# Which engine makes the one-hot masks of the first dense chunk of PEER

## The chip, the cores and the metric

The kernel runs on one core of one Trainium2 chip, as a single launch, all data in float32. The metric is the device time of the launch in microseconds (us). The kernel before was timed three times: 2476.5 us median, 2471.58 to 2482.26. A measurement of it can tell a change of about 0.5% (12 us) from none.

## The reference, cut to what matters

One layer of a transformer-like backbone works on 128 context tokens and 512 latent tokens. Its last part, the PEER mixer, is the one that the change touches. For each chunk of 128 tokens it does this:

```python
q = (x @ w_q).reshape(PEER_CHUNK, PEER_HEADS, 2, PK_HALF)
s = jnp.einsum('chpd,hpnd->chpn', q, sub_keys)
st, it = lax.top_k(s, PEER_TOPK)                     # 16 best of 128, per half key
cand = st[:, :, 0, :, None] + st[:, :, 1, None, :]   # 256 pairs
best, pos = lax.top_k(cand, PEER_TOPK)
eidx = take_along_axis(it0 * N_KEYS + it1, pos)      # 8 heads x 16 = 128 experts per token
g = jax.nn.softmax(best)
act = jax.nn.gelu(jnp.einsum('chkd,cd->chk', u_tab[eidx], x))
return jnp.einsum('chk,chkd->cd', g * act, v_tab[eidx])
```

There are 16384 experts, and each has a row of 1024 numbers in the table u and one in v. An expert's number is `key0 * 128 + key1`. Every token asks for 128 rows of u and 128 of v. There are five chunks: one of context tokens (0) and four of latent tokens (called C1, C1 + 1, C3 and C4 in the code).

## The kernel before, in words

**Rows by gather.** GpSimd issues one indirect DMA for each "turn" (lines 2205 to 2219). A turn fetches the k-th expert row of u or v for all 128 tokens of a chunk, 512 KB. The turns have a fixed order, `turns`, made from `steps` (lines 305 to 320), and land in a ring of buffers whose open slots change by step (`open_slots`, line 332). A slot is filled again only when its reader has signalled (`row_used`, line 2218), and GpSimd issues strictly in order.

**Who reads the rows.** Rows of u go to VectorE: `rows` (line 1590) forms one dot product per turn (line 1602). Rows of v of the context chunk are, in the step looked at here, read by TensorE: `weighted_rows` (line 1053) multiplies a row by a diagonal matrix of weights and adds it up in two PSUM banks (4 matmuls of 512 columns in the records, line 1063). ScalarE makes the diagonal (`diags`, line 1363).

**The dense chunks.** For the chunks C1 and C1 + 1 (`DENSE`) v isn't gathered. Instead a dense 128 x 16384 matrix of weights is built and multiplied with the whole table v later (line 1108). The matrix is built token by token: for a token, TensorE multiplies a one-hot matrix of key1 with a one-hot matrix of key0, the latter scaled by the weights of the 128 experts. Both have the 128 experts on the partitions and the 128 key numbers in the columns. Four tokens form a group (`BUILD = 4`), so that a chunk has `BUILDS = 32` groups of 2 x 4 one-hot tiles of 128 x 128. Two buffers `hots[0]` (in `work`) and `hots[1]` (in `h2_all`) serve even and odd groups in turn.

**One group of the first dense chunk, engine by engine.** The group m, counted from 0, goes like this:

- ScalarE (lines 1423 to 1428) first makes the diagonals that are due (`diags`), then runs `scale_hots`, then `move_weights`. Where m is in `SCALAR_HOTS`, `scale_hots` makes the one-hots itself: 8 ACTIVATEs Square(id - column), one for each 128 x 128 tile, and one Relu(1 - 2 * square) over all 1024 columns. Where m isn't in it, it waits for VectorE (`hot_ready`, line 1391). In both cases it then scales the four tiles of key0 (line 1394) and signals `hot_scaled`. `move_weights` waits for TensorE's products of the same group (`w_full`) and copies them in two ACTIVATEs, one to `dense_w` in `big`, one to a stage in `h_all` that SyncE stores to DRAM for each four groups.
- TensorE (lines 1088 to 1090) first adds the context v rows that are due (`weighted_rows`), then waits for `hot_scaled` and makes the products (`weights`, line 1075; 8 records of line 1083).
- VectorE (lines 2136 to 2147) works off its u rows of chunk C1 + 1 up to the turn `hots_at[m]`, calls `one_hots(0, m)`, which returns at once for m in `SCALAR_HOTS` and otherwise makes all 8 tiles in one comparison of 1024 columns (line 2092), and between these it routes further chunks (top 16, pairs, ids: lines 1754 to 1778).

The step has 164 turns: 128 of u for chunk C1 + 1 and 36 of v for the context chunk, so that about five turns and one v row fall to each group. After the 32 groups all three engines meet: VectorE's `step_end(C1 + 1)` needs a Square and a Tanh of ScalarE (`gelu_dots`, line 1430), and ScalarE comes to these after its last group. Then the second dense chunk is built in the same way; there VectorE makes all one-hots and ScalarE scales them (lines 1432 to 1437), as before and after the change.

In the profile the tiles have these names: `work<-vcols,attn` is a Square of even groups, `work<-work,iota` the Relu, `h_all<-attn,vcols` VectorE's one-hots of odd groups, `work<-work,attn` and `h_all<-h_all,attn` the scaling of even and odd groups, `big<-bank` and `h_all<-bank` the two copies of `move_weights`, `work<-ident,gw` a diagonal. All of ScalarE's have line 1135, that of the helper `run`.

Of the kernel before, what the change touches and what calls it, by code (L numbers as in the profile page):

```python
# [36 lines left out]
def hybrid_step(nc, ins, outs, ada_scratch):  # L37
# [255 lines left out]
    BUILDS = SLOTS // BUILD  # L293
# [3 lines left out]
    ALONE = 24  # L297


    SCALAR_HOTS = range(0, BUILDS, 2)  # L300


    FRONT, BESIDE, V0_FIRST, V0_NEXT = 48, 32, 12, 36
# [62 lines left out]
    with ExitStack() as ctx:  # L366
# [753 lines left out]
        def _(act):  # L1120
# [254 lines left out]
            def scale_hots(i, m):  # L1375

                b, weight = BUILDS * i + m, ids_T[DENSE[i]][1]
                if m == 0:
                    act.wait_ge(ids_ready, i + 1)
                if i == 0 and m in SCALAR_HOTS:  # L1380
                    if b >= 2:
# [8 lines left out]
                else:  # L1390
                    act.wait_ge(hot_ready, b + 1 - len([n for n in SCALAR_HOTS if n <= b]))
                for t in range(BUILD):
# [66 lines left out]
        def _(dve):  # L1459
# [620 lines left out]
            def one_hots(i, m):  # L2080

                if i == 0 and m in SCALAR_HOTS:
                    return
                b = BUILDS * i + m
                both = ids_T[DENSE[i]][0].rearrange("p (s t) -> p s t", s=2)
                shape = [P, 2, BUILD, P]
                if m == (0 if i or 0 not in SCALAR_HOTS else 1):
                    dve.wait_ge(x_ready, 2 * len(DENSE))
# [184 lines left out]
```

## Time and profile before

| what | value |
|---|---|
| median of three runs | 2476.5 us (2471.58 to 2482.26) |
| profiled execution | 2483.76 us, span 2482.0 us |
| busy share of the span: TensorE, VectorE, ScalarE, GpSimd | 70%, 76%, 20%, 43% |
| DMA, mean over the span | 304 GB/s |
| first dense chunk's groups | 1288.6 to 1532.7 us |
| second dense chunk's groups | 1537 to 1612 us |
| product with the table v | 1612 to about 2085 us |

The busy shares are averages over stages that have different limits. The change acts in one of them, the 244 us of the first dense chunk, and it is that stretch that has to be read. "Clock" in the views is the TensorE clock that was granted as a share of full speed (2.4 GHz; 0.5 is 1.2 GHz).

### The profile page before, as it was taken

To read this page: it belongs to the slowest core of one execution; us is meant where nothing else is said; L and a number is where in the kernel's file an instruction comes from. 1 tells how busy PE (TensorE), PEld (TensorE's weight loads), DVE (VectorE), ACT (ScalarE), POOL (GpSimd) and SP (SyncE) were. 2 spreads that over 40 slices of the span, in tenths; PEclk is the share of its full clock that TensorE was granted. 3 is DMA by queue.
4 is the path that set the end of the run, shared out by engine and by line. 5 is a ranking of instruction groups with operands and counts; after the bars stand their busy time and mean duration, and the time that the engine had idled before them with its cause. 6 is when DMAs were issued, how large, how long until landed. Compare 5 with 4: busy or idle time off the path is not lost.

```text
span 2482.0 us, 21809 instructions
## 1 busy us (share of the span) xinstructions
PE 1733.5 (70%) x6720; PEld 1074.7 (43%) x6720; DVE 1879.7 (76%) x3982; ACT 500.6 (20%) x1271; POOL 1059.8 (43%) x1028
## 2 busy tenths in 40 slices
PE   5788879999789998913326646699999995000376
PEld 4777734544474484510013323566566663000122
DVE  3642879766894668896989978888788968988844
ACT  2631136400141001100015545700000000000011
POOL 0000001156333524436636665344344466777664
PEclk8899989999899999965557777899999997555688
DMA  9797724489655958659969998599999999999996
GB/s 344 239 324 254 226 97 136 136 295 361 207 179 193 349 180 287 253 203 358 353 221 366 369 348 313 188 350 411 414 406 414 411 411 411 409 372 334 392 373 263
DMA packets 290091, 753.71 MB, mean 304 GB/s; under 512 B 21800, under 2 KB 133176, under 8 KB 288440
## 3 DMA queue, kind: packets, MB, share of 16 engines
q0 software_dynamic: 147456, 536.94, 58.0%
q1 hardware_dynamic: 142520, 215.39, 24.6%
q8 instruction: 54, 0.88, 0.1%
q14 instruction: 61, 0.50, 0.1%
HBM read 740.93 MB, written 11.31 MB: 303 GB/s over the span
## 4 chain that ended last, share of the span: by engine, by line
DVE 35%; PE 23%; DMA 16%; issue 10%; ACT 5%; POOL 4%; PEld 2%; another core or an unknown queue 2%; SPq 1%; DVEq 0%; PEldq 0%; POOLq 0%; ACTq 0%
PE bank L831 6%; PE bank L1063 6%; PE pair L831 4%; ACT work L1135 4%; DMA work<-in_peer_u_dram,eidx 3%; DVE attn L1602 3%; DVE big L1602 3%; DVE big L1614 3%; DMA h_all<-in_peer_u_dram,eidx 3%; PE bank L1015 3%; DMA big<-in_peer_u_dram,eidx 3%; PE bank L1083 2%; DVE work L1602 2%; DMA big<-in_peer_v_dram,eidx 2%
## 5 line engine op out<-in xcount | busy, mean ns | idle before, releaser
L1063 PE MATMUL bank<-big,work 128*128 128x512 f32 x176 | 109.2, 764 | 388.7 <-issue 277.3
L831 PE MATMUL bank<-big 128*128 128x512 f32 (+1 forms) x1120 | 342.4, 465 | 33.2 <-DVEq L1470 19.5
L2194 POOL DMA_INDIRECT h_all<-in_peer_u_dram,eidx x109 | 122.0, 1120 | 527.7 <-DVEq L2063 323.4
L831 PE MATMUL pair<-big 128*128 128x128 f32 (+1 forms) x1216 | 334.0, 431 | 10.5 <-issue 9.1
L1108 PE MATMUL bank<-h_all,big 128*128 128x512 f32 x608 | 268.1, 597 | 6.0 <-DMA h_all<-in_peer_v_dram 6.0
L831 PEld LDWEIGHTS bank<-big 128*128 128x128 f32 x1120 | 184.2, 202 | 185.0 <-issue 179.5
L831 PEld LDWEIGHTS pair<-big 128*128 128x128 f32 x1216 | 186.2, 195 | 144.3 <-issue 142.0
L2194 POOL DMA_INDIRECT attn<-in_peer_u_dram,eidx x166 | 165.6, 997 | 178.5 <-DVE dots L1602 105.3
L1063 PEld LDWEIGHTS bank<-big,work 128*128 128x128 f32 x176 | 39.2, 236 | 444.6 <-issue 425.7
L1602 DVE CUSTOM_DVE_ANT_0 attn<-attn,pair 128x1024 f32<-128x1024 f32 x166 | 199.5, 1219 | 35.0 <-DMA attn<-in_peer_u_dram,eidx 26.7
L1108 PEld LDWEIGHTS bank<-h_all,big 128*128 128x128 f32 x608 | 180.5, 297 | 89.4 <-DMA h_all<-in_peer_v_dram 7.2
L2194 POOL DMA_INDIRECT ring_more<-in_peer_u_dram,eidx x119 | 125.6, 1056 | 186.1 <-DVE dots L1576 87.3
L2194 POOL DMA_INDIRECT big<-in_peer_u_dram,eidx x139 | 135.7, 976 | 114.7 <-DVE dots L1602 52.8
L1602 DVE CUSTOM_DVE_ANT_0 big<-big,pair 128x1024 f32<-128x1024 f32 x139 | 163.4, 1218 | 8.0 <-DMA big<-in_peer_u_dram,eidx 4.7
L2194 POOL DMA_INDIRECT work<-in_peer_u_dram,eidx x107 | 107.2, 1002 | 105.9 <-DVE dots L1602 56.9
L1602 DVE CUSTOM_DVE_ANT_0 work<-work,pair 128x1024 f32<-128x1024 f32 x107 | 128.1, 1218 | 16.0 <-DMA work<-in_peer_u_dram,eidx 9.7
L2194 POOL DMA_INDIRECT attn<-in_peer_v_dram,eidx x88 | 93.8, 1066 | 99.6 <-DVE gf_row L1614 52.9
L2194 POOL DMA_INDIRECT big<-in_peer_v_dram,eidx x97 | 95.1, 980 | 51.1 <-issue 24.7
L1576 DVE CUSTOM_DVE_ANT_0 h_all<-h_all 128x1024 f32<-128x1024 f32 x78 | 94.4, 1227 | 29.6 <-DMA h_all<-in_peer_u_dram,eidx 19.7
L2194 POOL DMA_INDIRECT work<-in_peer_v_dram,eidx x87 | 93.4, 1074 | 33.4 <-issue 20.4
L1108 PE MATMUL bank<-gf_row,big 128*128 128x512 f32 x208 | 97.0, 610 | 12.9 <-DMA gf_row<-in_peer_v_dram 12.8
L2194 POOL DMA_INDIRECT ring_more<-in_peer_v_dram,eidx x77 | 82.6, 1073 | 50.9 <-issue 19.7
(319 smaller groups left out, 3114.4 us busy)
## 6 DMA issues: line engine op xcount, KB each, us to landing
big<-in_w_in_dram SPq DMA_DIRECT2D x44, 1024.0 KB, 10.2
h_all<-in_peer_v_dram SPq DMA_DIRECT2D x76, 512.0 KB
big<-in_w_ada_dram SPq DMA_DIRECT2D x24, 1024.0 KB, 10.3
big<-in_peer_w_q_dram SPq DMA_DIRECT2D x16, 1024.0 KB, 5.3
gf_row<-in_peer_v_dram SPq DMA_DIRECT2D x26, 512.0 KB
work<-in_peer_v_dram SPq DMA_DIRECT2D x26, 512.0 KB
big<-in_w_rnn_o_dram SPq DMA_DIRECT2D x8, 1024.0 KB, 6.9
big<-in_w_attn_o_dram SPq DMA_DIRECT2D x8, 1024.0 KB, 8.4
```

The source lines that it names most:

```text
L831: last = nc.tensor.matmul(u[:, 0:n], w[:, k, col:col + P], src[:, k, 0:n], start=(k == 0), stop=(k == KD - 1))
L1015: last = nc.tensor.matmul(u[:, 0:TC], mixT[:, k, t * P:(t + 1) * P], w[:, k, :], start=(k == 0), stop=(k == KD - 1))
L1063: last = nc.tensor.matmul(psum[i][:, :], diag[:, (n - 1) % DIAGS, :], ring[r][:, i * 512:(i + 1) * 512], start=(k == first_by_tensor[c]), ...
L1083: last = nc.tensor.matmul(psum[2 + b % 2][:, t * P:(t + 1) * P], hot_b[at], hot_a[at], start=True, stop=True)
L1108: last = nc.tensor.matmul(psum[2 * (c % 2) + h][:, :], dense_w[c][:, q % 2, :, n % QI], v_tile[r][:, h * 512:(h + 1) * 512], start=(n == 0 ...
L1135: return nc.scalar.activation(out, in_, func, **kw)
L1576: V.tensor_tensor_reduce(ring0[r], ring0[r], h2_all[:, 0, :], 1.0, 0.0, ALU.mult, ALU.add, dots[:, s_:s_ + 1]).then_inc(slot0_used, 1)
L1602: V.tensor_tensor_reduce(ring[r], ring[r], x_at[c][:, :], 1.0, 0.0, ALU.mult, ALU.add, dots[:, k:k + 1]).then_inc(row_used["vector"], 1)
L1614: V.scalar_tensor_tensor(a_, ring[r], gw[:, c, k:k + 1], a_, ALU.mult, ALU.add)\
L2194: g.indirect_dma_start(dst, None, ins["peer_" + table][0], bass.IndirectOffsetOnAxis(ap=eidx[:, c, k:k + 1], axis=0)).then_inc(landed, 16)
```

## The change

One line. The set of groups for which ScalarE makes the one-hots held every second one, and now holds all 32.

```diff
-    SCALAR_HOTS = range(0, BUILDS, 2)
+    SCALAR_HOTS = range(BUILDS)
```

What follows from it in the code: in `scale_hots` the 16 odd groups of the first dense chunk take the first branch, so that ScalarE runs 8 Squares and a Relu for each (line 1387 and line 1389), behind a wait for `w_full` of the group that used the buffer before. In `one_hots` VectorE returns at once for all groups of this chunk. The wait of the second dense chunk on `hot_ready` counts from fewer signals (line 1391). In line 2087 the special case for m = 1 no longer comes up, and for the second dense chunk it is m = 0, as before. Nothing changes in the order of the turns, in the ring or in what TensorE computes.

## Rows read from the trace of the kernel before

**Rows 1.** Busy time by stretch: window, length, engines' busy (instructions), clock, DMA share, GB/s.
```profile
1288.50:1532.70 244.20, 140.93 (x393) 77.36 (x393) 216.69 (x503) 126.78 (x374) 151.53 (x154) 0.72 0.93 350
1532.70:1612.00 79.30, 50.23 (x267) 41.12 (x267) 65.19 (x91) 58.58 (x198) 30.54 (x23) 0.85 0.61 197
...
1700.00:1800.00 100.00, 93.95 (x214) 63.04 (x213) 74.59 (x189) 1.59 (x2) 45.01 (x49) 0.97 1.02 413
```

**Rows 2.** Waits of ScalarE, then VectorE, 1288 to 1533 (1537): total us, times, longest.
```profile
ACT big L1135 <- PE bank L1083: 59.1, 21, 4.4
ACT big L1135 <- remote: 39.4, 5, 13.7
...
ACT h_all L1135 <- DVE h_all L2092: 0.5, 1, 0.5
...
DVE gel L1627 <- ACT gel L1135: 1.4, 1, 1.4
```

**Rows 3.** ScalarE in order of time, a pair of groups: start us, us, what.
```profile
1302.07 0.38 ACT L1135 ACTIVATE big<-bank 128x256 f32<-128x256 f32 x1 [4.30 <-PE bank L1083]
...
1302.90 2.44 ACT L1135 ACTIVATE work<-vcols,attn 128x128 f32<-128x128 f32 x8
1305.37 1.15 ACT L1135 ACTIVATE work<-work,iota 128x1024 f32<-128x1024 f32 x1
1306.56 1.28 ACT L1135 ACTIVATE work<-work,attn 128x128 f32<-128x128 f32 x4
1309.38 0.38 ACT L1135 ACTIVATE big<-bank 128x256 f32<-128x256 f32 x1 [1.54 <-issue]
...
1310.21 1.27 ACT L1135 ACTIVATE h_all<-h_all,attn 128x128 f32<-128x128 f32 x4
1315.75 0.38 ACT L1135 ACTIVATE big<-bank 128x256 f32<-128x256 f32 x1 [4.27 <-PE bank L1083]
```

**Rows 4.** TensorE in order of time, the same pair of groups.
```profile
1307.88 1.46 PE L1083 MATMUL bank<-work 128*128 128x128 f32 x8 [2.84 <-ACT work L1135]
1310.38 3.78 PE L1063 MATMUL bank<-work 128*128 128x512 f32 x4 [1.03 <-issue]
1313.95 1.76 PE L1083 MATMUL bank<-h_all 128*128 128x128 f32 x8
```

**Rows 5.** Instructions grouped by form, 1288.5 to 1532.7: count, busy us, mean ns, idle before.
```profile
L1135 ACT ACTIVATE work<-vcols,attn 128x128 f32<-128x128 f32 x128 | 39.0, 393 | 0.0
...
L1135 ACT ACTIVATE work<-work,iota 128x1024 f32<-128x1024 f32 x16 | 18.4, 1148 | 0.5
...
L2092 DVE TENSOR_TENSOR h_all<-attn,vcols 128x1024 f32<-128x1024 f32 x16 | 19.5, 1222 | 0.2 <-PE bank L1083 0.2
```

**Rows 6.** ScalarE in order of time: the stage's first Squares, and what follows its last group.
```profile
1288.56 2.44 ACT L1135 ACTIVATE work<-vcols,attn 128x128 f32<-128x128 f32 x8
...
1532.74 0.30 ACT L1135 ACTIVATE gel<-dots 128x128 f32<-128x128 f32 x1
```

**Rows 7.** ScalarE in order of time: the two longest of five waits named remote.
```profile
1435.12 0.38 ACT L1135 ACTIVATE big<-bank 128x256 f32<-128x256 f32 x1 [11.12 <-remote]
...
1492.30 0.38 ACT L1135 ACTIVATE big<-bank 128x256 f32<-128x256 f32 x1 [13.70 <-remote]
```

**Rows 8.** TensorE in order of time: the products that these two copies waited for.
```profile
1424.05 2.07 PE L1083 MATMUL bank<-work 128*128 128x128 f32 x8 [1.03 <-ACT work L1135]
...
1479.32 1.05 PE L1083 MATMUL bank<-h_all 128*128 128x128 f32 x8
```

**Rows 9.** TensorE in order of time: products of an even group at either clock.
```profile
1498.12 1.16 PE L1083 MATMUL bank<-work 128*128 128x128 f32 x8 [1.34 <-ACT work L1135]
...
1510.44 2.08 PE L1083 MATMUL bank<-work 128*128 128x128 f32 x8 [2.83 <-issue]
```

**Rows 10.** Busy time by stretch: an even group, then an odd group (columns as in rows 1).
```profile
1302.07:1309.38 7.31, 3.44 (x12) 1.84 (x12) 7.23 (x17) 5.70 (x17) 5.50 (x6) 0.95 0.88 286
1309.38:1315.75 6.37, 5.34 (x12) 3.07 (x12) 6.24 (x21) 2.10 (x7) 2.90 (x4) 0.53 1.00 392
```

## The prediction

> **What bounds the kernel now.** I read the busy time by stretch first, because the change acts in one stage only. In the 244.2 us of the first dense chunk [rows 1] VectorE is busy for 216.7 us (89%), ScalarE for 126.8 (52%), TensorE for 140.9 and the DMA engines for 93%. By these shares VectorE is the engine to relieve, and ScalarE has 117 us to spare. Shares don't say what ends a wait, so the second view is that of the waits [rows 2]. ScalarE waited 59.1 us for TensorE's products, 39.4 us for something that the view calls remote, and 0.5 us for VectorE's one-hots. At the stage's end it is VectorE that waits 1.4 us for ScalarE. So VectorE is full, but hardly late.
>
> The third view is the order of time on ScalarE and TensorE over one pair of groups [rows 3, 4]; the reader is to see a closed loop. ScalarE copies group 1 out at 1302.07, makes a diagonal, runs 8 Squares (to 1305.34), the Relu (to 1306.52) and four scalings (to 1307.84). TensorE starts its products 0.04 us later, at 1307.88, and ScalarE copies them out at 1309.38, 0.04 us after their end at 1309.34. The even group took 7.31 us, all of it a chain ScalarE, TensorE, ScalarE. The odd group after it is another chain: ScalarE is done with its scalings at 1311.48, but TensorE is still adding a context v row (1310.38 to 1314.16) and makes its products behind it, so ScalarE stands idle for 4.27 us and copies at 1315.75: 6.37 us. Each engine does its part in program order, so nothing overlaps the next group. This loop sets the pace of the stage. VectorE and GpSimd keep step with it, since GpSimd fetches in order and a slot with a v row comes free when TensorE has read it.
>
> **What the change removes.** 16 comparisons of 1222 ns on VectorE, 19.5 us [rows 5]. VectorE waits for ScalarE at the end of the stage already [rows 2], so nearly all of this turns into more idle time. Of what it frees, ScalarE's direct wait of 0.5 us is certain; I count it at nothing, since the odd groups' times below contain it. The `hot_ready` wait of the odd groups goes too; what is late next there is either the v row on TensorE or ScalarE's own new work.
>
> **What it adds.** 16 times 8 Squares and a Relu on ScalarE. Busy time alone would be 39.0 + 18.4 = 57.4 us [rows 5]; in order of time one set takes 1306.56 - 1302.90 = 3.66 us [rows 3], as the Squares overlap a little, so 16 x 3.66 = 58.6 us. Part of this lies beside the v row on TensorE. In the odd group of [rows 3, 4] the scalings begin at 1310.21. With 3.66 us ahead of them they end at 1310.21 + 3.66 + 1.27 = 1315.14, against 1314.16 for the end of the v row. So they are last by about 1 us, TensorE starts its products then, and the group has the shape and the length of an even one. The 4.27 us of idle time are the cover, and they hold all but this 1 us. In groups in which the v row runs at the full clock the cover is smaller and more shows.
>
> **The sum by group length.** The stage runs from the first Square at 1288.56 to 1532.74, where ScalarE turns to the GELU [rows 6]; the last copy and diagonals take its last 1.1 us, so that 32 groups take 243.1 us. Five remote waits are in that. Each loss is the copy's start less the end of the products it waited for: 1435.12 - 1426.12 = 9.0 and 1492.30 - 1480.37 = 11.9 for the two longest [rows 7, 8], and 4.9, 2.1 and 2.5 for the others in the same view, 30.4 us together. 212.7 us are left for 32 undisturbed groups, 6.65 us each. If every group is like the even one of 7.31 us, 32 take 233.9 us: +21.2. The even length isn't fixed: its chain contains the products, 1.46 us in the pair shown, 1.16 at best and 2.08 at worst elsewhere [rows 4, 9]. That makes 7.01 to 7.93 us and +11.6 to +41.1 us for the stage. The granted clock was 0.95 in the even group and 0.53 in the odd one [rows 10], so TensorE will meet both levels again. It now stands idle for longer in every odd group, which speaks for the low level rather than the high one; the groups at the end of the stage have 2.08. I take 7.38 us, a little above the pair: 236.2 - 212.7 = +23 us.
>
> A term of unknown sign are the remote waits. The trace doesn't say what they wait for. From below: they go with the full DMA queues (DMA share 0.93 in the stage [rows 1]), the slower pace thins these out, and all 30.4 us go. From above: they come with the number of instructions that ScalarE runs (374 now, 144 more), 39% more of them: +12 us. The nearest rows are the waits themselves [rows 7], and I leave them as they are, at 0.
>
> The Trainium skill has a rule on what this new work costs beyond its columns, in "VectorE: DVE Perf Modes", section "The TRN2 errata": a fixed latency per instruction for operands in SBUF, to be paid by each small tile, so that it advises tiles of 512 elements or more. That speaks against this change, which puts 8 instructions of 128 columns in the place of one of 1024. The trace agrees in kind: 8 Squares take 2.44 us, the Relu of as many columns 1.15 us [rows 3]. The sum above goes by the rows.
>
> **After the stage.** Nothing gives it back. The second dense chunk starts when ScalarE is through, and 1532.7 to 1612 isn't touched by the change. From 1612 on the product with the table v keeps TensorE at 94% and the DMA engines at 1.02 [rows 1]; its bytes are fixed and its gathers wait for ring slots, so the delay of its start moves the end by as much. The profiled execution took 2483.76 us, 7.3 us over the median of the runs; it would go to 2483.8 + 23 = 2507, and the median from 2476.5 to 2499.5 us, which I forecast as 2499.
>
> **The rivals.**
>
> *The loss is cancelled by the remote waits.* If most of the 30.4 us go with the thinner DMA queues, 23 - 25 = -2 leaves 2475 us. For it: in the two longest waits GpSimd went on issuing while the others stood. Against it: nothing shows that the queue is the cause. To get under 2464 the stage would also need the short group length of 7.01.
>
> *VectorE sets the pace after all.* It was busy for 89% of the stage and for nearly all of both groups of the pair, 7.23 of 7.31 us and 6.24 of 6.37 [rows 10]. If its u rows are what keeps the slots and so the v rows back, the 19.5 us off its path shorten the stage, to 2476.5 - 19.5 = 2457 us. It decides when the v rows, not the scalings, start TensorE's products. Against it: ScalarE waited only 0.5 us for VectorE, and TensorE's products started 0.04 us after the scalings in the even group.
>
> *The remote waits grow.* With 39% more instructions on ScalarE, or with one such wait more of the longer kind (9.0 to 11.9 us), and the low clock in most groups (+35): 2476.5 + 35 + 12 = 2523 us. The Trainium skill holds that instruction fetch isn't a price here: "Runtime: NRT & Kernel Launch", section "Instruction fetch mechanics", has the sequencer fetch blocks of 256 instructions ahead, mostly hidden. No row here shows whether the remote waits are such fetches; by that page the growth would be nothing.
>
> *The change doesn't do what it says.* The branch in `scale_hots` asks for chunk and m only, so I see no way, and give it nothing.
>
> **How the numbers follow.** Forecast, loop slower by 11 to 41 us with the remote waits about as they are: 0.69. Cancelled by these waits: 0.12. VectorE sets the pace: 0.06. Waits grow: 0.13. The range runs from 2481, which takes in the best group length with some of the waits gone, to 2518, the worst group length. About 0.5% (12 us) is what a measurement can tell from no change. Slower by more than that takes the growing waits and nearly all of the forecast (its lowest corner, +11.6, is left out): 0.80. Within it: the rest of the forecast and most of the cancelled case, 0.14. Faster: VectorE's case, 0.06.
>
> **What would show it.** Right: a stage of about 267 us between the first Square and the GELU; odd groups of 7.0 to 7.9 us, 0.04 us between the last scaling and the products in odd groups as well; ScalarE's wait for the products down from 59.1 us to about 25; VectorE waiting for ScalarE at the GELU for far more than 1.4 us, or standing idle ahead of that for rows; DMA share in the stage under 0.9; the stretches behind it as long as before. The group length failed if undisturbed odd groups take under 7 us. The forecast as a whole fails if the remote waits fall below 15 us or grow above 55, or if the stretch from the stage's end to the kernel's end isn't the 950 us of now.

## The result, and the profile after

The changed kernel takes 2494.7 us (median of 10 runs, 2490.94 to 2508.16), the kernel before 2481.35 us on the same chips (10 runs, 2471.58 to 2486.87). The ratio is 1.0063, with a 95% interval of 1.0045 to 1.0081: 0.6% slower, 13.4 us. The forecast was slower by 23 us (2499). The sign, the place and the mechanism held; the size was too large by some 10 us. That 2494.7 lies only 4 us from 2499 is in part luck: the kernel before came out 4.9 us above the 2476.5 that the forecast started from.

The busy time by stretch of the changed kernel answers [rows 1]. Columns are window, length, then busy us (instructions) of PE, PEld, DVE, ACT and POOL, granted clock, DMA share and GB/s.

```profile
1285.10:1542.90 257.80, 155.86 (x393) 72.98 (x393) 200.36 (x487) 183.78 (x518) 146.12 (x154) 0.69 0.90 332
1542.90:1620.00 77.10, 53.13 (x256) 43.26 (x257) 60.15 (x73) 56.91 (x191) 27.03 (x20) 0.78 0.57 185
1700.00:1800.00 100.00, 89.72 (x205) 60.48 (x205) 77.21 (x192) 1.59 (x2) 38.77 (x42) 0.95 1.02 412
```

The stage of the first dense chunk is 257.8 us long, where it was 244.2. ScalarE is busy for 57.0 us more (183.8 against 126.8), VectorE for 16.3 us less. VectorE had the highest busy share of the four engines before, 89%, was relieved, and the stage grew by 13.6 us. From the stage's end to the span's end it is 2492.1 - 1542.9 = 949.2 us, and it was 2482.0 - 1532.7 = 949.3. So all of the change lies in this stage and none of it is given back. The profiled executions differ by 10.2 us (2493.96 against 2483.76), 3.4 us less than the stage, since this execution came to the stage 3.4 us earlier.

ScalarE and TensorE in order of time over a pair of groups, to be held beside [rows 3, 4]:

```profile
1299.25 0.39 ACT L1135 ACTIVATE big<-bank 128x256 f32<-128x256 f32 x1 [1.25 <-PE bank L1083]
...
1300.08 2.44 ACT L1135 ACTIVATE work<-vcols,attn 128x128 f32<-128x128 f32 x8
...
1306.26 0.38 ACT L1135 ACTIVATE big<-bank 128x256 f32<-128x256 f32 x1 [1.25 <-issue]
...
1307.09 2.44 ACT L1135 ACTIVATE h_all<-vcols,attn 128x128 f32<-128x128 f32 x8
1309.57 1.15 ACT L1135 ACTIVATE h_all<-h_all,iota 128x1024 f32<-128x1024 f32 x1
1310.75 1.28 ACT L1135 ACTIVATE h_all<-h_all,attn 128x128 f32<-128x128 f32 x4
1313.27 0.38 ACT L1135 ACTIVATE big<-bank 128x256 f32<-128x256 f32 x1 [1.25 <-PE bank L1083]
...
1300.24 3.65 PE L1063 MATMUL bank<-ring_more,work 128*128 128x512 f32 x4 [1.04 <-ACT work L1135]
1305.06 1.16 PE L1083 MATMUL bank<-work 128*128 128x128 f32 x8 [1.17 <-ACT work L1135]
1307.26 3.66 PE L1063 MATMUL bank<-work 128*128 128x512 f32 x4 [1.04 <-ACT work L1135]
1312.08 1.16 PE L1083 MATMUL bank<-h_all 128*128 128x128 f32 x8 [1.16 <-ACT h_all L1135]
```

The even and the odd group are now the same. ScalarE's idle time ahead of the odd group's copy is 1.25 us, where it was 4.27. The v row ends at 1307.26 + 3.66 = 1310.92, the scalings at 1312.03, and the products start at 1312.08: the scalings are last, by 1.1 us. Both groups are 7.01 us long.

The waits answer [rows 2]: ScalarE's, then VectorE's at the stage's end (total us, times, longest).

```profile
ACT big L1135 <- remote: 29.5, 3, 10.4
ACT big L1135 <- PE bank L1083: 29.1, 19, 2.2
...
DVE gel L1627 <- ACT gel L1135: 7.9, 1, 7.9
```

ScalarE's wait for the products fell from 59.1 to 29.1 us: the idle time was filled with the new work. VectorE waits 7.9 us at the GELU where it waited 1.4, though it has 19.5 us less to do.

### The profile page after: what moved, and what is told of

It is laid out like the page before. It is cut to its first block, busy times and chain, and to the rows that moved or that the text cites. A ratio compares the mean times of both kernels' runs of the same rounds, so it can differ in the third digit from the quotient of the medians.

```text
span 2492.1 us, 21936 instructions
## 1 busy us (share of the span) xinstructions
PE 1750.5 (70%) x6720; PEld 1075.2 (43%) x6720; DVE 1863.7 (75%) x3966; ACT 557.7 (22%) x1415; POOL 1050.9 (42%) x1028
## 4 chain that ended last, share of the span: by engine, by line
DVE 35%; PE 21%; DMA 16%; issue 9%; ACT 8%; POOL 5%; PEld 2%; another core or an unknown queue 2%; SPq 1%; DVEq 0%; PEldq 0%; ACTq 0%; POOLq 0%
PE bank L831 6%; PE bank L1063 5%; DMA ring_more<-in_peer_u_dram,eidx 4%; DMA work<-in_peer_v_dram,eidx 4%; ACT work L1135 4%; PE pair L831 4%; DVE attn L1602 3%; ACT h_all L1135 3%; DVE big L1602 3%; PE bank L1015 3%; DVE big L1614 3%; DMA attn<-in_peer_u_dram,eidx 3%; DMA work<-in_peer_u_dram,eidx 2%; DVE work L1602 2%; PE bank L1083 2%
## 5 line engine op out<-in xcount | busy, mean ns | idle before, releaser
L1063 PE MATMUL bank<-big,work 128*128 128x512 f32 x176 | 116.8, 811 | 388.2 <-issue 279.6
L831 PE MATMUL bank<-big 128*128 128x512 f32 (+1 forms) x1120 | 343.8, 467 | 32.7 <-DVEq L1470 19.6
L1108 PE MATMUL bank<-gf_row,big 128*128 128x512 f32 x208 | 98.2, 617 | 13.6 <-DMA gf_row<-in_peer_v_dram 13.6
```

The costliest lines, as they stand in the source:

```text
L831: last = nc.tensor.matmul(u[:, 0:n], w[:, k, col:col + P], src[:, k, 0:n], start=(k == 0), stop=(k == KD - 1))
L1063: last = nc.tensor.matmul(psum[i][:, :], diag[:, (n - 1) % DIAGS, :], ring[r][:, i * 512:(i + 1) * 512], start=(k == first_by_tensor[c]), ...
L1108: last = nc.tensor.matmul(psum[2 * (c % 2) + h][:, :], dense_w[c][:, q % 2, :, n % QI], v_tile[r][:, h * 512:(h + 1) * 512], start=(n == 0 ...
```

## The experiments

"Stage" is the time in the profiled execution from ScalarE's first instruction of the groups to the GELU's Square. "Late copies" is what copies cost that began over 0.3 us after their products had ended; nearly all of these waits are named remote, two of about 9 us (in e5 and e8) are named issue. "Undisturbed" is the time of the 32 groups without them (the stage holds 1.1 us more behind the last copy). A stop elsewhere in a group, ahead of the one-hots or the scalings, stays in it; e1 and e2 have such stops. In the reordered kernels a copy no longer follows its own products, so that there is nothing to take out. The comparison is the kernel before on the same chip.

| kernel | groups by ScalarE | time, before | ratio (95%) | stage | undisturbed | late copies |
|---|---|---|---|---|---|---|
| before | 16 | 2481.4 | | 244.2 | 212.2 | 30.9 |
| after | 32 | 2494.7, 2481.4 | 1.0063 (1.0045 to 1.0081) | 257.8 | 231.8 | 24.9 |
| e1 VectorE makes all | 0 | 2493.9, 2485.1 | 1.0042 (1.0028 to 1.0056) | 251.2 | 219.5 | 30.5 |
| e2 filler | 16 | 2483.7, 2485.1 | 1.0000 (0.9983 to 1.0017) | 253.1 | 224.2 | 27.8 |
| e3 reordered, all | 32 | 2471.0, 2485.1 | 0.9946 (0.9924 to 0.9969) | 234.3 | | |
| e4 reordered, half | 16 | 2479.6, 2485.1 | 0.9977 (0.9960 to 0.9995) | 240.4 | | |
| e5 split | 16 and 16 halves | 2481.0, 2482.2 | 1.0004 (0.9985 to 1.0023) | 245.8 | 214.8 | 29.9 |
| e6 three of four | 24 | 2487.3, 2482.2 | 1.0019 (1.0000 to 1.0038) | 255.0 | 219.2 | 34.6 |
| e7 half rows, all | 32 | 2498.3, 2482.2 | 1.0084 (1.0054 to 1.0114) | 256.9 | 237.0 | 18.8 |
| e8 half rows, before | 16 | 2477.1, 2482.2 | 0.9991 (0.9972 to 1.0010) | 238.2 | 209.6 | 27.5 |
| e9 more products | 32 | 2516.7 (a second execution took 3765.2) | | 276.9 | 254.2 | 21.6 |
| e10 e3 again | 32 | 2474.8, 2484.4 | 0.9942 (0.9923 to 0.9961) | 232.7 | | |
| e11 reordered, 24 | 24 | 2473.7, 2484.4 | 0.9963 (0.9943 to 0.9982) | 234.5 | | |

The stage is from one execution each, and a single kernel's executions spread by 10 us and more. So the times decide, and the stage says where.

### Is it VectorE's load or the loop?

**e1: VectorE makes all one-hots.**

```diff
-    SCALAR_HOTS = range(0, BUILDS, 2)
+    SCALAR_HOTS = range(0)
```

> VectorE makes the one-hots of all 32 groups of the first dense chunk. Theory L (the pace is a closed loop ScalarE - TensorE - ScalarE, 7.0 us long where ScalarE makes the one-hots, 5.8 us where VectorE does): the loop would need only 32 x 5.8 = 186 us and some 30 us of remote waits, so it is no longer the bound; VectorE has 216.6 + 19.5 = 236 us of work and becomes it. Stage 240 to 250 us, time within 8 us of the kernel before (2474 to 2489), VectorE busy for over 94% of the stage. Rival V (VectorE's load sets the pace of the kernel before as well): 19.5 us more on it cost 19.5 us, 2500 us, a stage of 262 us.

Measured: 8.8 us slower by the medians, between the two theories and outside the range of either, in the time and in the stage (251.2 us). The stretch and the waits of ScalarE in it show a bound that the kernel before did not have:

```profile
1287.90:1539.10 251.20, 145.38 (x393) 75.59 (x394) 231.53 (x517) 72.05 (x229) 156.27 (x154) 0.73 0.91 338
...
ACT h_all L1135 <- DVE h_all L2092: 28.9, 9, 6.9
ACT work L1135 <- DVE work L2092: 26.5, 8, 7.6
```

ScalarE waits 55.4 us for VectorE's one-hots, where it waited 0.5 us [rows 2]. VectorE is busy for 92% of the stage, not for 94%. So VectorE does become the bound one step from the kernel before, on the other side, and the kernel before lay close to both bounds: making more one-hots on VectorE costs 0.4%, on ScalarE 0.6%. The theory's range was too low because it took most of VectorE's idle time as usable; some 20 of the 27 us stayed.

**e6: half of the change.** Groups 3, 7, 11 and so on stay with VectorE.

```diff
+    SCALAR_HOTS = [m for m in range(BUILDS) if m % 4 != 3]
```

> The change for half of the odd groups: ScalarE makes the one-hots of three groups of four. Theory L: 8 groups more of the 7.0 us kind, half of the changed kernel's cost: +6 to +8 us on before, 2490 to 2492 us, stage 249 to 252 us. Rival V: a gain first, as VectorE is relieved, and a loss only where ScalarE becomes the bound: 2480 or under.

Measured: +5.1 us by the medians (ratio 1.0019, interval 1.0000 to 1.0038). Half of the change's cost lies within the interval, but the median is short of the range expected and the profiled stage, 255.0 us, is beyond it. There is no gain on the way. The 16 odd groups show both kinds side by side: those of ScalarE take 7.0 to 7.9 us, those of VectorE 3.9 to 6.2.

**e7 and e8: the pair with half of the row traffic.** The u gathers of the stage bring 512 of 1024 columns, from other rows of the table, so that the dot products of chunk C1 + 1 are those of other data. Only the transfers shrink.

```diff
...
+                if table == "u" and c == C1 + 1:
+                    dst, src = dst[:, 0:D // 2], src.rearrange("e (a d) -> (e a) d", a=2)
...
```

> The changed kernel, with the gathers of the u rows of chunk C1 + 1 (the 128 u turns of this stage) cut to 512 of 1024 columns, from other rows of the table, so the dot products of that chunk are wrong; all instructions are otherwise the same. The transfers of the stage fall by 39%. Theory Q (the remote waits come with full DMA queues): they fall below 8 us in all, the stage to 232 to 240 us, time 2470 to 2480. Theory N' (they come whatever the queues do): three waits of 8 us each stay, stage 255 us, time 2493. Either way the undisturbed groups take 7.0 to 7.9 us.

> The kernel before, with the same cut of the u gathers of chunk C1 + 1 to 512 columns. Theory L: the stage is the loop of 212 us and what is left of the remote waits (Q: 212 to 222 us; N': 243), and the pair e7 - e8 differs by the loop's cost alone, 19 us. Rival V: VectorE has 216.6 us of work and some idle time, the stage can't fall below 230 us, and the pair differs by 10 us or less.

One line of each, the stretch of the stage:

```profile
1284.30:1541.20 256.90, 160.79 (x393) 76.93 (x393) 199.26 (x487) 184.46 (x518) 146.17 (x154) 0.67 0.69 211
```

```profile
1282.40:1520.60 238.20, 136.22 (x393) 73.90 (x393) 216.59 (x503) 126.74 (x373) 153.39 (x154) 0.75 0.73 228
```

With a DMA share of 0.69 the stage of the changed kernel is as long as with 0.90 (256.9 and 257.8 us). So the transfers don't bound it, and the kernel before gained nothing that could be measured from having fewer of them (0.9991). The two stages differ by 18.7 us and the times by 21.2, near the 19 that theory L named and twice the 10 that rival V allows. By the table the 18.7 is a difference of two numbers: the undisturbed groups differ by 237.0 - 209.6 = 27.4 us, the late copies by 18.8 - 27.5 = -8.7. Of the theories on these waits, Q (they come with full queues, and fall under 8 us) is refuted: three of 5.0, 6.8 and 7.0 us stay in e7, and 27.5 us in e8 at a DMA share of 0.73, against 30.9 at 0.93. Theory Q's lengths of the stages weren't met either.

### Is the added work hidden under the v row?

**e5: split.** In odd groups ScalarE makes the key1 half, VectorE the key0 half.

```diff
+                    if i == 0:
...
+                        for t in range(BUILD):
+                            at = P + m * BUILD + t
+                            chain.mark(run(hots[b % 2][:, 1, t, :], iota128[:, :], ACT.Square, scale=-1.0, bias=both[:, at:at + 1]))
+                        chain.wait()
+                        chain.link(run(hots[b % 2][:, 1, :, :], hots[b % 2][:, 1, :, :], ACT.Relu, scale=-2.0, bias=iota16[:, 1:2]))
```

> The kernel before, but in each odd group ScalarE makes the one-hots of key1 (4 Squares and a Relu of 512 columns, some 2.0 us) and VectorE those of key0 (512 columns). Theory L (closed loop, with ScalarE's idle time under the context v row as cover): in the nine odd groups of 6.3 us and more the 2.0 us are hidden wholly, since ScalarE stands idle for over 4 us there; in the others up to 1 us shows. Time 2479 to 2487 where before has 2484, stage 242 to 250 us. Rival B (ScalarE's added work costs by its amount): more than half of the change's cost, +7 us or more, 2491. Rival V (VectorE's load sets the pace): half of 19.5 us is gained, 2475.

Measured: 1.0004 (0.9985 to 1.0023), no change that 5 us would show. Of its first odd group, ScalarE and TensorE in order of time:

```profile
1293.58 1.27 ACT L1135 ACTIVATE h_all<-vcols,attn 128x128 f32<-128x128 f32 x4
1294.88 0.72 ACT L1135 ACTIVATE h_all<-h_all,iota 128x512 f32<-128x512 f32 x1
1295.64 1.28 ACT L1135 ACTIVATE h_all<-h_all,attn 128x128 f32<-128x128 f32 x4
1298.59 0.39 ACT L1135 ACTIVATE big<-bank 128x256 f32<-128x256 f32 x1 [1.67 <-PE bank L1083]
...
1293.74 3.78 PE L1063 MATMUL bank<-big,work 128*128 128x512 f32 x4 [1.04 <-ACT work L1135]
1297.31 1.24 PE L1083 MATMUL bank<-h_all 128*128 128x128 f32 x8
```

The scalings end at 1296.92, the v row at 1297.52. ScalarE has 32 us more to do over the stage (158.8 against 126.8 us), and nothing of it shows, as the forecast's cover of 4.27 us says. VectorE's relief shows nothing either. A cost of ScalarE's work and a gain of VectorE's relief could cancel in this time. Against that stand the groups themselves: in 11 of the 16 odd ones the products follow the v row at once, as in the rows above, so the scalings weren't late there. Over all, an odd group (without its late copy) takes 5.98 us on average where it took 5.80, and an even one 7.43 where it took 7.45. What costs in the change is the part of its 3.66 us that sticks out from under the v row, 1.1 us in the pair shown above.

### Is it the loop's order?

**e3 and e4: the next group first.** ScalarE makes diagonal, one-hots and scaling of group m + 1 before it copies group m. Instructions, buffers and engines are the same. The loop of the second dense chunk has this order in the kernel before already (lines 1432 to 1437).

```diff
+            diags(hots_at[0])
+            scale_hots(0, 0)
             for m in range(BUILDS):
-                diags(hots_at[m])
-                scale_hots(0, m)
+                if m + 1 < BUILDS:
+                    diags(hots_at[m + 1])
+                    scale_hots(0, m + 1)
                 move_weights(0, m)
```

> The changed kernel (ScalarE makes all one-hots), but ScalarE makes diagonal, one-hots and scaling of group m + 1 before it copies group m out. Same instructions and buffers, other order. Theory L: the loop is opened, a group costs the busiest engine: ScalarE 5.7 us, VectorE 200.4 / 32 = 6.3 us, the transfers 0.90 x 256.7 / 32 = 7.2 us at full DMA share. Stage 225 to 238 us, time 2462 to 2476, under both kernels. Rival V (VectorE, or the ring of rows, sets the pace): no change against the changed kernel, 2494 us.

> The kernel before with the same order as the third run: group m + 1 scaled before group m is copied. ScalarE makes every second group's one-hots. Theory L: ScalarE's 5.7 and 2.1 us leave the loop, VectorE with 216.6 us and the transfers are the bound: stage 228 to 240 us, time 2464 to 2478; the third run is faster than this one by up to 8 us, since VectorE has 19.5 us less in it. Rival V: no change against the kernel before, 2481 us.

Measured: with all one-hots on ScalarE 0.9946, 14.0 us under the kernel before, and so some 27 us (14.0 + 13.4) under its twin in the old order, the changed kernel. With half of them 0.9977, 5.5 us under before, 1.6 us short of the range expected. ScalarE of e3 in order of time over one group:

```profile
1404.19 0.36 ACT L1135 ACTIVATE big<-bank 128x256 f32<-128x256 f32 x1
1404.46 0.37 ACT L1135 ACTIVATE h_all<-bank 128x256 f32<-128x256 f32 x1
1404.72 0.40 ACT L1135 ACTIVATE work<-ident,gw 128x128 f32<-128x128 f32 x1
1405.02 2.45 ACT L1135 ACTIVATE h_all<-vcols,attn 128x128 f32<-128x128 f32 x8
1407.50 1.15 ACT L1135 ACTIVATE h_all<-h_all,iota 128x1024 f32<-128x1024 f32 x1
1408.68 1.28 ACT L1135 ACTIVATE h_all<-h_all,attn 128x128 f32<-128x128 f32 x4
1409.87 0.36 ACT L1135 ACTIVATE big<-bank 128x256 f32<-128x256 f32 x1
```

No idle time stands before the copy: it is of products that were done long ago. A group without a stop takes 5.68 us here, against 7.01. Over the stage it is 234.3 / 32 = 7.3 us, since ScalarE still stands for 34.1 us in ten waits named remote and for some 17 us in others. So the new order doesn't remove the remote waits. The stage is as long as the changed kernel's groups without their late copies (231.8 + 1.1 us); the runs don't tell how much of the gain is the shorter group and how much is that a late wait no longer adds to the loop. The stretch of e3, and the stretch and one wait of e4:

```profile
1286.40:1520.80 234.40, 130.31 (x393) 71.99 (x393) 197.94 (x487) 181.56 (x518) 146.19 (x154) 0.75 0.97 366
```

```profile
1285.80:1526.20 240.40, 127.99 (x393) 70.24 (x394) 215.16 (x503) 125.32 (x374) 151.28 (x154) 0.76 0.95 356
...
ACT h_all L1135 <- DVE h_all L2095: 88.9, 13, 13.5
```

With the loop open the DMA share is 0.97 in e3 and 0.95 in e4, and in e4 ScalarE waits 88.9 us for VectorE's one-hots. Here relieving VectorE seems to pay: the same edit, all one-hots to ScalarE, costs 13 us in the closed loop and gains 8.5 us by the medians (2479.6 to 2471.0) in the open one, though the two intervals overlap.

**e10: e3 with more rounds.**

> The same kernel as the third run, on another chip and with more rounds, to fix its gain: 10 to 18 us under the kernel before (ratio 0.993 to 0.996).

Measured 0.9942 (0.9923 to 0.9961): the gain stands. By the medians of this chip it is 9.7 us, at the lower edge of the 10 to 18 expected.

**e11: the same order with 24 groups on ScalarE.**

> The third run's order with ScalarE making the one-hots of three groups of four. Theory: with the loop open VectorE's and the transfers' load count; VectorE has 9.8 us more than in the third run and 9.8 less than in the fourth, so the time lies between the two, 2471 to 2480 where before has 2485 (ratio 0.995 to 0.998), and not under the third run.

Measured 0.9963 (0.9943 to 0.9982). The intervals of e10 and e11 overlap, and by the medians (2474.8 and 2473.7) e11 isn't behind. Both have a DMA share of 0.97 in the stage, so there is little left for VectorE's load to decide. Which of the two is better isn't settled.

### What are the remote waits?

**e2: filler.** 144 ACTIVATEs of one column in ScalarE's idle time.

```diff
                 last.then_inc(hot_scaled, 1)
+                if i == 0 and m not in SCALAR_HOTS:
+                    for t in range(9):
+                        run(pad[:, t:t + 1], iota16[:, t:t + 1], ACT.Identity)
```

> The kernel before, with 9 ACTIVATEs of one column added on ScalarE in each odd group, between the scaling and the copy, where it stands idle for 3 to 4 us; as many instructions as the change adds (144), without their work in the chain. Theory L: they lie in the idle time; time as before within 4 us (2477 to 2485), groups as long as before, five remote waits of some 30 us in all. Rival N (the number of ScalarE's instructions is what costs, by remote waits that come once for so many instructions): the waits move to every eighth group as in the changed kernel, or grow by 39%, +12 us: 2493 us.

Measured 1.0000 (0.9983 to 1.0017): the number of ScalarE's instructions costs nothing that shows. That is against rival N and with the page that the prediction weighed, "Runtime: NRT & Kernel Launch" of the Trainium skill, section "Instruction fetch mechanics", which calls the cost of fetching the next block mostly hidden. Still, the profiled execution wasn't as expected. Its groups were to be as long as before, and took 224.2 us for 212.2: it has stops that "late copies" doesn't count, of 4.0 and 5.1 us on ScalarE with no partner named, and of 4.4 us for VectorE's one-hots. Nor did the late waits stay as they were; there are three long ones, at groups 9, 17 and 25. That was the pattern which N named as well, so it says nothing for either. This execution (2491.8 us) was the slowest of the kernel's ten.

**e9: more products.** The late copies of before, after and e2, e5, e6 and e7 stood at groups 9 or 10, 17 or 18, and 25 or 26, in some of them at others as well (12 in before, 20 and 29 in e6), and e8 has 9, 10, 20 and 25. TensorE's program is the same in all of these. It is the same in e1 too, which has them at 3, 11, 15, 18, 19 and 26, so the places aren't as fixed as the expectation below says. One thing sits right ahead of the usual places in every one of these kernels and was moved by no run: the groups 8, 16 and 24 have two v rows each (8 matmuls of 512 columns).

```diff
-                for t in range(BUILD):
+                for t in [*range(BUILD), *([BUILD - 1] * 2 if i == 0 else [])]:
```

> The changed kernel, but TensorE makes the fourth product of each group of the first dense chunk three times (the same values over themselves): 16 records of line 1083 and its weight loads more per... 6 products in the place of 4, so 12 matmul records in a group where there were 8 besides the v row's. The remote waits of all kernels but the reordered ones stood at groups 9 or 10, 17 or 18, 25 or 26, whatever ScalarE and VectorE ran. Theory P (they come once for a certain number of TensorE's instructions, 8 groups' worth now): with 8 instructions more on some 28 to 32 in a group, they come every 6 to 7 groups, four or five of them, at groups like 7, 14, 20, 27. Rival (they come by time or by group number): three, at 9 or 10, 17 or 18, 25 or 26. The groups themselves get 0.6 to 1.0 us longer by the added products: stage about 280 us, time 2515 to 2530.

Measured: five waits named remote, at groups 6, 9, 16, 24 and 26. That has the number of theory P and two of the three places of its rival. It decides nothing, and it rests on one execution; why the other took 3765.2 us isn't known.

## Why the prediction was right or wrong

**The bound: right.** The stage's pace is the loop of ScalarE and TensorE. e7 and e8 show it with some 37% of the bytes taken away (211 GB/s for 332, 228 for 350), e3 by opening the loop with the same work on each engine. VectorE's busy share of 89% was no sign of a bound; its 1.4 us of wait at the end of the stage and ScalarE's 0.5 us for it [rows 2] were the better reading. But the kernel before was close to the other bound, VectorE's load, as e1 shows.

**What it removes: right.** 16 comparisons, 19.5 us, gained nothing that shows: VectorE waits for longer at the GELU. In e5 half of this work goes and the time stays.

**What it adds: right in mechanism.** In the odd group the scalings are last by 1.1 us, for 1 us predicted; the lag from scalings to products is 0.05 us for the 0.04 forecast. The 1.2 us between the prediction's 57.4 and 58.6 us are the short gaps between the instructions of a set; the prediction puts them down to overlap, which is wrong. ScalarE is busy for 57.0 us more (57.4 predicted), and its wait for the products is 29.1 us (about 25 predicted).

**The group length: mis-sized.** Predicted 7.38 us, measured 231.8 / 32 = 7.24. The step that was off is the one on the clock: more idle time in the odd groups was to speak for the low level, and with it for slow products. Its premise holds for half of the groups only. In the pair shown TensorE's idle time ahead of the products grew in the odd group (from none to 1.16 us) but shrank in the even one (from 2.84 to 1.17 us, as the v row takes 3.65 us there and not 1.98). Over the stage it didn't grow: 103 us before (244.2 - 140.9), 102 after (257.8 - 155.9). What the trace shows is the v row of most groups at the low level for nearly all of its length and the products behind it mostly at 1.16 us, the best length that they have when they wait for the scalings. Seven of the 32 groups took 7.9 us or more: five with products of 2.08 us, and groups 8 and 24, in which a second v row was last. The others took 7.0 to 7.3. The granted clock over the stage is 0.69 after 0.72, so it did fall, but for the most part in the v row, where it is covered.

Without late copies an odd group went from 5.80 us on average to 7.25, and an even one from 7.45 to 7.22, though nothing of its work changed. 16 x 1.45 less 16 x 0.23 is the growth of the undisturbed groups, 19.6 us (231.8 - 212.2) for 23.5 predicted, which is 4 of the missing us. So the stage is 257.8 us and not 267, and its DMA share 0.90, at the edge of what the prediction asked for.

**The remote waits: left at 0, and they fell.** Counted as late copies they cost 30.9 us before and 24.9 after: -6.0 us, inside the bounds given, and the term that was sized worst. 19.6 - 6.0 = 13.6 us is the growth of the stage measured. One execution of a kernel says little on such waits, but the nine executions that have them fall in two heaps. Where ScalarE makes all one-hots in the old order they cost 18.8 to 24.9 us (after, e7, e9). Where it makes fewer they cost 27.5 to 34.6 (before, e1, e2, e5, e6, e8). So the change probably takes 3 to 16 us off them; why it should isn't shown. The prediction's rival in which they cancel the loss named full queues as the cause, and with 37% fewer bytes they fell by 3 to 6 us only (e8, e7). Its sign was right, and it had a part in the result. Without this fall the stage would have grown by 19.6 us, nearer to the 23 forecast.

**After the stage: right.** 949.2 us for 949.3, DMA share 1.02 as before.

**The rivals.** VectorE sets the pace: refuted by e5, e6 and e8, and by the result. The waits grow: refuted by e2 for ScalarE's number of instructions. The cause of the remote waits stays open. They don't grow with ScalarE's instructions and don't go with the row traffic. TensorE's instruction count wasn't told apart from mere position or from the double v rows. In e3 the Relu, which waits for nothing but ScalarE's own Squares, stands for 5.4 us under the same name, so they need no late partner.

## What to carry to other kernels

Busy shares say which engine is full, not which one is late. Before work is moved to an engine that is idle half of the time, look at what its idle time lies beside and how long it is: 2.0 us added to each odd group cost nothing that shows (e5), and 3.66 us lengthened it by 1.45 us. Where two engines hand one item to and fro in program order, try issuing the next item's work before fetching back the last one's. Here that was worth more than either shift of load between the engines: some 27 us for the same instructions, and a shift that cost 13 us in the old order gained 8.5 by the medians in the new one.

## What the runs showed of the hardware

TensorE's two clock levels fell on other work after the change. In the changed kernel's pair of groups, in the v row and then from the end of it through the products (columns as in [rows 1]):

```profile
1307.50:1310.50 3.00, 3.00 (x4) 0.92 (x4) 2.86 (x18) 2.97 (x8) 1.04 (x2) 0.50 0.99 344
1311.00:1313.50 2.50, 1.16 (x8) 0.97 (x8) 2.33 (x9) 1.25 (x5) 1.88 (x2) 1.00 1.03 364
```

The 4 matmuls of the v row take 3.66 us after 1.04 us of idle time, at the low level but for their end. The 8 records of products after 1.16 us of idle time take 1.16 us. In the kernel before it was the other way round in the even group: its v row took 1.98 us at a granted clock of 1.00 (1303 to 1305), and the clock fell within the products, to 0.60 from 1308.5 to 1309. With 2.8 us of idle time ahead of them the products of even groups took 1.29 to 2.08 us. After the change the low level fell mostly on the part of the chain that another engine covered; in five groups it fell on the products too, and they took 2.08 us.
